# Reordering ScalarE's work in the attention layer of a two-layer decoder: exponentials in pairs, one sigmoid a step, other PSUM banks for the turned heads

## The diff under test

- ScalarE issues the Exps of units u and u + 1 together, ahead of the evictions of both units; evictions (`fox_evict`) and weight copies (`fox_hi`) are now separate calls, and the copies come last.
- Gate blocks are evicted by a plain Copy; one Sigmoid over both (128x1024), `gates`, follows in unit 14 of each step, with a semaphore of its own (`f_gate`) that VectorE's gating waits for.
- Turned heads leave bank 1 for banks of the dense blocks that are idle then (`TURN_BANKS`), with new waits on both sides.
- At the beginning the k block is evicted before the DMA of the forget bias; the second norm is taken by halves; the first k head is turned inside the last v block, the second q head inside the first dense half of unit 0, which now runs ahead of that unit's transposes.
- VectorE normalises a step's first two heads (`heads_out(s, 0)`) before the copy of unit 9's transposes.

```diff
-        TURN_ORDER = [[(0, 0), (1, 0), (0, 1), (1, 1)]] + [[(0, 0), (0, 1), (1, 0), (1, 1)]] * (GROUPS - 1)
+        TURN_ORDER = [(0, 0), (0, 1), (1, 0), (1, 1)]
         TURN_AT = {2: (0, 1, 1), 10: (1, 0, 0), 12: (1, 0, 1), 14: (1, 1, 0)}
+        TURN_BANKS = [(3, 7, 6, 7)] + [(6, 4, 5, 6)] * (GROUPS - 2) + [(6, 4, 5, 5)]
...
-            return 4 * s + TURN_ORDER[s].index((f, w)) + 1
+            return 4 * s + TURN_ORDER.index((f, w)) + 1
         def turn_of(s, u):
+            if (s, u) == (0, 0):
+                return 0, 1, 0
             if u not in TURN_AT:
...
-            return 3 if s == 0 and (f, w) != (1, 1) else 1
+            return TURN_BANKS[s][TURN_ORDER.index((f, w))]
...
-            def fox_dense(s, b):
+            def fox_evict(s, b):
                 n = 4 * L + 6 + 8 * s + b
                 g = s + 1
                 what, j, bank = dense_of(s, b)
                 act.wait_ge(pe_blk, n + 1)
-                if s < 0 and b > 2:
-                    hi_ahead(n // 4, n % 4)
                 if what == "g":
-                    S.activation(gs[:, j, :], ps[bank + j][:, :], ACT.Sigmoid).then_inc(fx_g, 1)
+                    S.activation(gs[:, j, :], ps[bank + j][:, :], ACT.Copy).then_inc(fx_g, 1)
                 elif what in "qk" and j:
...
                                      ps[bank + i][:, :].rearrange("p (t v) -> p t v", v=GW), ACT.Copy).then_inc(fx_v, 1)
-                if s >= 0:
-                    hi_ahead(n // 4, n % 4)
+            def fox_hi(s, b):
+                n = 4 * L + 6 + 8 * s + b
+                hi_ahead(n // 4, n % 4)
+            def exponents(s, u):
+                n, c = P * (unit(u)[1] + 1), UNITS * s + u
+                act.wait_ge(s_ns, c + 1)
+                if c >= 2:
+                    act.wait_ge(s_tr, c - 1)
+                S.activation(prob[:, u % 2, 0:n], scr[u % 2][:, 0:n], ACT.Exp, scale=-1.0,
+                             bias=small[:, c:c + 1], accum_out=den[:, c:c + 1]).then_inc(s_p, 1)
+            def gates(s):
+                act.wait_ge(fx_g, 2 * s + 2)
+                S.activation(gs[:, :, :], gs[:, :, :], ACT.Sigmoid).then_inc(f_gate, 1)
...
             hi_ahead(L, 0)
-            fox_dense(-1, 3)
+            fox_hi(-1, 3)
+            fox_evict(-1, 3)
             act.wait_ge(f_pe, 1)
...
             act.wait_ge(ac, 2)
             S.activation(gs[:, 0, :], gs[:, 0, :], ACT.Ln, bias=1.0).then_inc(f_ln, 1)
-            fox_dense(-1, 4)
-            fox_dense(-1, 5)
+            fox_evict(-1, 5)
             act.wait_ge(f_out, 1)
             act.dma_start(fscr, gs[0:HEADS, 1, :]).then_inc(f_dram, 16)
-            S.activation(small[:, 63:64], mhalf[:, 0:1], ACT.Exp)
+            fox_hi(-1, 4)
             act.wait_ge(f_dram, 16)
             forget(0)
-            fox_dense(-1, 6)
+            fox_hi(-1, 5)
+            S.activation(small[:, 63:64], mhalf[:, 0:1], ACT.Exp)
             turned_out(0, 0, 0)
-            fox_dense(-1, 7)
-            turned_out(0, 1, 0)
             turned_out(0, 0, 1)
+            fox_hi(-1, 6)
+            fox_evict(-1, 7)
             for s in range(GROUPS):
...
                         act.wait_ge(s_ns, UNITS * s)
                     forget(s + 1)
-                for u in range(UNITS):
-                    n, c = P * (unit(u)[1] + 1), UNITS * s + u
-                    act.wait_ge(s_ns, c + 1)
-                    if c >= 2:
-                        act.wait_ge(s_tr, c - 1)
-                    S.activation(prob[:, u % 2, 0:n], scr[u % 2][:, 0:n], ACT.Exp, scale=-1.0,
-                                 bias=small[:, c:c + 1], accum_out=den[:, c:c + 1]).then_inc(s_p, 1)
-                    if s and u == 1:
-                        y_upper(s - 1)
-                    if turn_of(s, u):
-                        turned_out(*turn_of(s, u))
-                    for s_, b in ended(s, u, FENDS):
-                        fox_dense(s_, b)
+                for u in range(0, UNITS, 2):
+                    exponents(s, u)
+                    exponents(s, u + 1)
+                    for v in (u, u + 1):
+                        dense = [(-1, 7)] if s == v == 0 else ended(s, v, FENDS)
+                        for s_, b in ended(s, v, FENDS):
+                            fox_evict(s_, b)
+                        if v == UNITS - 2:
+                            gates(s)
+                        if turn_of(s, v):
+                            turned_out(*turn_of(s, v))
+                        if s and v == 0:
+                            y_upper(s - 1)
+                        for s_, b in dense:
+                            fox_hi(s_, b)
             y_upper(GROUPS - 1)
...
                 for w in range(2):
-                    root(f_var, 2 * s + w + 1, 16, f_rst, 16 * w)
+                    for i in range(2):
+                        root(f_var, 4 * s + 2 * w + i + 1, 8, f_rst, 16 * w + 8 * i)
             for n in (3, 4):
...
                         pe.wait_ge(*((fx_g, 2 * s) if s else (fx_q, 2)))
+                        if s:
+                            pe.wait_ge(f_lo, turns_done(s, 1, 0))
                     elif what == "k":
                         pe.wait_ge(*((fx_v, 2 * g) if s else (fx_q, 4)))
+                        pe.wait_ge(f_lo, turns_done(s, 1, 1))
                     elif s == GROUPS - 1:
                         pe.wait_ge(fx_v, 2 * g)
+                    elif what == "g":
+                        pe.wait_ge(fx_q, 4 * g + 2)
                     else:
-                        pe.wait_ge(fx_q, 4 * g + (2 if what == "g" else 4))
+                        pe.wait_ge(fx_q, 4 * g + 4)
+                        pe.wait_ge(f_lo, turns_done(g, 0, 0))
                 if what == "g":
...
                 pe.wait_ge(f_nrm, 4 * s + 2 * w + 2)
-                if turns_done(s, f, w) > 1:
+                if s:
                     pe.wait_ge(f_lo, turns_done(s, f, w) - 1)
+                    if (f, w) == (0, 0):
+                        pe.wait_ge(fx_q, 4 * s + 4)
+                    elif (f, w) == (0, 1):
+                        pe.wait_ge(fx_g, 2 * s - 1)
+                    elif (f, w) == (1, 0):
+                        pe.wait_ge(fx_g, 2 * s)
+                    elif s < GROUPS - 1:
+                        pe.wait_ge(fx_v, 2 * s + 2)
+                elif f and w:
+                    pe.wait_ge(f_lo, 2)
                 for t in range(TT):
...
-            def transposes(s, u, turns):
+            def transposes(s, u):
                 c = UNITS * s + u
...
                 else:
                     pe.wait_ge(fx_v, 2)
-                if turns:
-                    pe.wait_ge(f_lo, turns)
                 if s and u == 1:
...
             for i in range(12, 16):
-                fox_half(-1, i)
+                fox_half(-1, i, (lambda: turn(0, 0, 1)) if i == 15 else None)
                 if i == 13:
                     turn(0, 0, 0)
-            turn(0, 1, 0)
-            turn(0, 0, 1)
             pe.wait_ge(f_out, 1)
             scores(0, 0)
-            done = turns = 0
+            done = 0
             for s in range(GROUPS):
...
                     elif u % 2 and s + 1 < GROUPS:
                         scores(s + 1, 0)
-                    transposes(s, u, turns)
                     between = None
                     if turn_of(s, u):
-                        turns = turns_done(*turn_of(s, u))
                         def between():
-                            pe.wait_ge(s_pt, UNITS * s + u + 1)
                             turn(*turn_of(s, u))
                     elif s and u == 0:
                         def between():
                             turn_o(s - 1, UNITS * s + 1)
-                    for i in FHALVES[s][u]:
+                    if s == u == 0:
+                        fox_half(0, 0, between)
+                    transposes(s, u)
+                    for i in FHALVES[s][u] if s or u else ():
                         fox_half(s, i, between)
...
                                     op=ALU.add).then_inc(fss, 1)
-                dve.wait_ge(fss, 4 * g + 2 * w + 2)
-                V.tensor_scalar(ssq[:, 16 * w:16 * w + 16], ssq[:, 16 * w:16 * w + 16], 1.0 / DH, EPS,
-                                ALU.mult, ALU.add).then_inc(f_var, 1)
+                    dve.wait_ge(fss, 4 * g + 2 * w + i + 1)
+                    at = slice(16 * w + 8 * i, 16 * w + 8 * i + 8)
+                    V.tensor_scalar(ssq[:, at], ssq[:, at], 1.0 / DH, EPS, ALU.mult, ALU.add).then_inc(f_var, 1)
             def normed(g, w):
-                dve.wait_ge(f_rst, 2 * g + w + 1)
                 for i in range(2):
+                    dve.wait_ge(f_rst, 4 * g + 2 * w + i + 1)
                     v = qkt[w][:, 2 * i:2 * i + 2, :].rearrange("p t (a d) -> p (t a) d", d=DH)
...
                     dve.wait_ge(ot_tr, 2 * s + f + 1)
-                    dve.wait_ge(fx_g, 2 * s + 2)
+                    dve.wait_ge(f_gate, s + 1)
```

(12 more changed lines are left out.)

## The program it belongs to

```python
def fox_mixer(h, w_in, b_f, qn_w, kn_w, w_out):
    B, S, _ = h.shape
    H, dh, blk = FOX_HEADS, FOX_HEAD_DIM, FOX_BLOCK      # 16, 64, 128
    proj = h @ w_in
    q, k, v, g, fz = jnp.split(proj, [D_MODEL, 2 * D_MODEL, 3 * D_MODEL, 4 * D_MODEL], axis=-1)
    q = rmsnorm(q.reshape(B, S, H, dh), qn_w).transpose(0, 2, 1, 3)
    k = rmsnorm(k.reshape(B, S, H, dh), kn_w).transpose(0, 2, 1, 3)
    v = v.reshape(B, S, H, dh).transpose(0, 2, 1, 3)
    logf = jax.nn.log_sigmoid(fz.astype(jnp.float32) + b_f.astype(jnp.float32))
    F = jnp.cumsum(logf, axis=1).transpose(0, 2, 1)
    ...
    def block(bi):
        ...
        s = jnp.einsum('bhqd,bhkd->bhqk', qb, k).astype(jnp.float32) * scale
        s = s + (Fq[..., :, None] - F[..., None, :])
        s = jnp.where(kpos[None, :] <= qpos[:, None], s, -jnp.inf)
        p = jax.nn.softmax(s, axis=-1)
        return jnp.einsum('bhqk,bhkd->bhqd', p.astype(v.dtype), v)

    o = lax.map(block, jnp.arange(S // blk))
    o = o.transpose(1, 0, 3, 2, 4).reshape(B, S, D_MODEL)
    o = o * jax.nn.sigmoid(g)
    return o @ w_out
```

## Baseline

| | |
|---|---|
| time, median of 3 runs | 1474.58 us (1471.47 to 1475.01) |
| time of the profiled execution, its span | 1476.3 us, 1474.5 us |
| TensorE matmul busy | 1399.3 us (95%) |
| VectorE busy | 774.9 us (53%) |
| ScalarE busy | 501.6 us (34%) |
| chain that ended last, by engine | TensorE 87%, VectorE 6%, ScalarE 4%, issue 2% |
| ScalarE's table loads in that chain, lines 526 and 587 | 1% each |

### One profiled run, no edit

The page is one execution under the profiler, slowest core; times in us unless marked ns, Lnnn a source line. Parts: engine busy times, 40 slices in busy tenths (PEclk is TensorE's granted clock), DMA queues, the critical chain, the costliest instruction groups (busy, mean ns, idle before and its releaser), DMA issues.

```text
span 1474.5 us, 21837 instructions
## 1 busy us (share of the span) xinstructions
PE 1399.3 (95%) x8152; PEld 1217.8 (83%) x8152; DVE 774.9 (53%) x1348; ACT 501.6 (34%) x771; POOL 162.5 (11%) x199
## 2 busy tenths in 40 slices
PE   2899999999999999999998898998999999999997
PEld 2688988989988888888997797987899888888887
DVE  7865757565775556653464454454466433244323
ACT  3423232413443223332253444444344322133220
POOL 8242415050000000000020101010000000000000
PEclk9899999999999999999999999999999999999999
DMA  9243334322365446542232121211023322323221
GB/s 374 100 167 130 116 115 140 119 72 58 106 243 179 171 180 230 189 170 85 73 105 97 57 87 58 86 51 51 29 86 101 100 86 85 108 92 99 88 69 58
DMA packets 47224, 169.95 MB, mean 115 GB/s; under 512 B 5025, under 2 KB 7201, under 8 KB 46385
## 3 DMA queue, kind: packets, MB, share of 16 engines
q1 hardware_dynamic: 46544, 164.73, 32.7%
q10 hardware_dynamic: 608, 4.23, 0.7%
HBM read 166.81 MB, written 2.13 MB: 115 GB/s over the span
## 4 chain that ended last, share of the span: by engine, by line
PE 87%; DVE 6%; ACT 4%; issue 2%; DMA 1%; POOL 0%; POOLq 0%; DVEq 0%; ACTq 0%; SPq 0%
PE bank L704 21%; PE bank L705 21%; PE bank L706 21%; PE bank L795 3%; PE bank L797 3%; PE bank L796 3%; PE bank L870 3%; PE bank L1066 2%; PE bank L1052 1%; PE bank L889 1%; PE bank L1034 1%; DVE modf L1262 1%; ACT whi L346 1%; ACT L587 1%; ACT L526 1%
## 5 line engine op out<-in xcount | busy, mean ns | idle before, releaser
L346 ACT ACTIVATE whi<-raw 128x1024 fp32r<-128x1024 f32 x204 | 215.2, 1055 | 267.7 <-PE bank L706 252.2
L1223 DVE TENSOR_TENSOR wlo<-raw,whi 128x1024 fp32r<-128x1024 f32 x204 | 251.4, 1246 | 17.1 <-ACT whi L346 17.1
L648 POOL TENSOR_TENSOR rst<-ssq,mhalf 128x2 f32<-128x2 f32 (+3 forms) x21 | 39.8, 1893 | 1166.7 <-DVE ssq L1171 954.2
L1471 DVE TENSOR_TENSOR scr<-scr 128x512 f32<-128x512 f32 x64 | 44.3, 692 | 124.9 <-ACT scr L494 124.9
L704 PE MATMUL bank<-h1hi,whi 128*128 128x512 f32 (+1 forms) x288 | 107.4, 373 | 0.8 <-DVE h1lo L1203 0.7
L704 PE MATMUL bank<-h3hi,whi 128*128 128x512 f32 (+1 forms) x288 | 107.5, 373 | 0.7 <-DVE h3lo L1203 0.6
L705 PE MATMUL bank<-h1lo,whi 128*128 128x512 f32 (+1 forms) x288 | 107.4, 373 | 0.0
L705 PE MATMUL bank<-h3lo,whi 128*128 128x512 f32 (+1 forms) x288 | 107.1, 372 | 0.0
L706 PE MATMUL bank<-h3hi,wlo 128*128 128x512 f32 (+1 forms) x288 | 107.1, 372 | 0.0
L704 PE MATMUL bank<-a1hi,whi 128*128 128x512 f32 (+1 forms) x288 | 106.6, 370 | 0.0
L705 PE MATMUL bank<-a1lo,whi 128*128 128x512 f32 (+1 forms) x288 | 106.5, 370 | 0.0
(11 more groups left out here) (249 smaller groups left out, 3161.0 us busy)
## 6 DMA issues: line engine op xcount, KB each, us to landing
raw<-stream SPq DMA_DIRECT2D x208, 512.0 KB, 4.1
mring<-mod_rows SPq DMA_DIRECT2D x80, 512.0 KB, 3.5
modf<-mod_rows SPq DMA_DIRECT2D x8, 1024.0 KB, 18.0
fb<-negf ACTq DMA_DIRECT2D x4, 1024.0 KB, 5.7
x<-x_t SPq DMA_DIRECT2D x2, 1024.0 KB, 7.9
out_t<-x SPq DMA_DIRECT2D x8, 256.0 KB, 2.2
cb<-c_row SPq DMA_DIRECT2D x1, 512.0 KB, 4.5
wf<-w_forget SPq DMA_DIRECT2D x1, 512.0 KB, 5.7
```

Of the source, the lines that this page charges most:

```text
L346: S.activation(whi[:, j, :], raw[:, j, :], ACT.Copy).then_inc(w_hi, 1)
L648: G.tensor_tensor(rst[:, at:at + n], ssq[:, at:at + n], mhalf[:, 0:n], ALU.pow).then_inc(done, 1)
L1223: V.tensor_tensor(wlo[:, j, :], raw[:, j, :], whi[:, j, :].bitcast(F32), ALU.subtract).then_inc(w_lo, 1)
L1471: V.tensor_tensor(scr[j % 2][:, :], scr[j % 2][:, :], scr[j % 2][:, :], ALU.mult).then_inc(ff_sq, 1)
```

## Forecast, written ahead of the run

TensorE bounds the attention layer and, where idle, waits for ScalarE. Waits 19, clock 8 and beginning 5 make 32 us, less about 1 for new waits: 1474.6 - 31 = 1443.6 us; predicted 1443 us, range 1434 to 1458.

## On the chip

The edit saved 2.7% of the run time.

The changed kernel takes 1435.12 us, median of 4 runs (1432.29 to 1437.01); the kernel before takes 1474.8 us beside it (1471.47 to 1476.32). The ratio is 0.9734, 95% interval 0.9713 to 0.9755: faster by 39.7 us. The profiled execution took 1434.17 us, its span is 1432.4 us.

The account below looks back on a forecast made before the run.

Parts of the forecast that it names:

- The direction: Whole kernel: faster by over 0.3% at chance 0.91, within 0.3% at 0.05, slower at 0.04.
- The waits in the steps: Attention layer, transposes of probabilities waiting for an Exp: 18 to 21 us of 21.3 us gone, 19 in the sum.
- four steps with two Sigmoids each make eight: Attention steps: matched the eight transpose waits for an Exp, 21.3 us in all, to eight Sigmoids.
- about 1 more: Beginning of attention: dense half ahead of the first transposes takes about 1 us of 5.8 us idle.
- The clock: TensorE in attention: about 10 us lost over 250 us and 3.5 over 25 us; 8 counted as given back.
- The beginning: Attention's start: 4 of 4.9 us of turned-head waits gone, about 1 us more from the dense half; 5 us.
- New waits: At turned heads and at the Sigmoid of a step's end: about 1 us lost.
- The case for slower: 12 later turns and blocks behind them each wait 3.2 us, clock falling: over 40 us, about 1484 us; slower 0.04.
- What brings the waits down: Attention steps: paired Exps ahead of evictions and Sigmoid, one pair of table loads a step instead of two; 18 to 21 us.
- load, copy, load back: One wait's chain before the Exp: 1.28 us Sigmoid table load, 1.05 us weight copy, 1.28 us load back to Exp.

## Afterwards

### Why the prediction was right, and which steps of it were off

**The main cause of the gain** is the order of ScalarE's work, which no longer puts a gate's Sigmoid and its two table loads between TensorE and the Exp that it waits for. Seven such waits, 20.4 us, fell to none, and TensorE's granted clock over the steps (800 to 1050 us) rose from 0.96 to 1.00, another 10 us: together some 30 of the 39.7 us. With the pairs of Exps alone, put into the kernel before, the time fell by 27.1 us to 1446.6 us. Another 8.1 us are the new beginning, read between two marks of the traces.

**The direction, the time and what bounds the layer: right.** I forecast 1443 us, range 1434 to 1458; measured were 1435.1 us. That TensorE bounds the layer and idles for ScalarE's Exp held, and the idle time that I named was the time that was gained.

**The waits in the steps: right, a little too small.** I took 19 of 21.3 us as gone; all went, and TensorE's idle time in the 250 us fell from 21.6 to 0.7 us. But "four steps with two Sigmoids each make eight" was a wrong reading that came out by chance: seven waits, 20.4 us, stand behind Sigmoids, the eighth Sigmoid left none, and the eighth wait, 0.95 us, belongs to the beginning, where I counted it once more, as "about 1 more" for the dense half ahead of the first transposes.

**The clock: the mis-sized term.** I counted 8 us as given back, because part of the low clock should fall in idle time. In the steps hardly any did: the clock was low in the busy stretches behind the waits (0.70 over 5.75 us, all of them busy, behind the wait that ended at 910.25 us), so the 10 us counted whole. At the beginning the reason held for a part: of the 8.1 us won there, 5.6 us were idle time, which leaves some 2.5 of the 3.5 us for the clock. The term was about 13 us, which is also what the 39.7 us measured leave beside 20.9 + 5.6 us of idle time. These 5 us too little, 2 us too little for the waits and 1 us of new waits that did not come make up the 8 us by which the forecast was too high.

**The beginning: right in idle time.** I forecast 5 us; TensorE's idle time between 775 and 800 us fell from 5.8 to 0.2 us.

**New waits: 1 us forecast, hardly any seen.** No wait of the steps for a turned head or an eviction in the new banks shows in the trace, and with the heads of the last three groups back in bank 1 the kernel took 1434.1 us against 1435.1 us: no cost or gain of the banks shows. The case for slower, waits at every later turn, did not arise.

**What brings the waits down: partly wrong.** I put it down to the pairs of Exps and to one pair of table loads a step instead of two. The pairs do bring it; the number of loads does not matter beside them: with two Sigmoids a step put back, 16 loads in the steps instead of 7, the kernel took 1434.1 us, no more than the changed kernel. And I overlooked that the change also swaps the eviction with the turned head, so that a finished gate block no longer stands behind a head that TensorE has yet to turn. In the kernel before, ScalarE stood idle (7.95 us in one place) until TensorE had turned a head in the middle of the unit, and only then loaded the Sigmoid's table for a gate block that was already done. With that swap alone, in the kernel before, the seven waits fell from 20.4 to 7.0 us and the time by 22.3 us to 1451.4 us. With the pairs and the single Sigmoid both undone the changed kernel still took 1443.7 us, which is the 1451.4 us of the swap less the 8.1 us of the beginning, to within half a microsecond. So the wait that I read as load, copy, load back began one instruction earlier, with the turned head, and two reorderings, each nearly enough by itself, were made at once.

**What stays open.** How the 8 us of the beginning share out among the earlier k eviction, the norms by halves and the dense half ahead of the first transposes was not tried. The pairs alone (1446.6 us) less the beginning would be 1438.5 us, 3.4 us above the changed kernel; what makes up that rest was not tried either. One Sigmoid a step without pairs (1442.2 us) against two without pairs (1443.7 us) is not told apart by their runs, 1439.9 to 1444.4 and 1443.0 to 1447.2 us.

### What to carry to other kernels

Where a chain of waits ends in an in-order engine, read that engine's own timeline back past the first busy instruction: an idle gap of several us there, ended by something unrelated to the work behind it, says that the order of the queue is the fault and not the cost of the instructions. Put what the bounding engine needs next (here the Exps) first, then what is already finished (the eviction), and last what still waits for the bounding engine. Count table loads only where they stand in that chain. And match each wait in the trace with its cause one by one: a count that agrees, eight and eight, can hide that one wait has another cause.

### What the runs showed of the hardware that was not expected

**In the steps the clock fell behind most of the long waits and behind none of the short ones.** In the kernel before TensorE waited 3.05 us for an Exp until 910.25 us, and the granted clock of the next 5.75 us was 0.70, so half of full speed in part of it. The two stretches, the wait and what follows it:

```profile
907.00:910.25 3.25, 0.20 (x2) 0.02 (x3) 0.56 (x3) 3.22 (x6) 0.00 (x0) 1.00 0.13 53
910.25:916.00 5.75, 5.75 (x25) 4.83 (x26) 2.32 (x7) 0.55 (x2) 0.00 (x0) 0.70 0.01 3
```

In the chain, dense matmuls that followed each other by 0.23 or 0.24 us follow by 0.43 us from 911.39 us on, the 1.2 GHz level in place of 2.4 GHz (start us, us, what):

```profile
911.15 0.24 PE bank L706
911.39 0.43 PE bank L704
```

Of the seven waits in the steps of the kernel before, all four of 3.05 us and one of 2.72 us were followed by a low clock (0.53 to 0.74 over the next 6 us or so); two of 2.73 and 2.74 us were not (1.00), and neither was one of 2.53 us in the changed kernel with the pairs undone. So the length of a wait alone does not tell. With seven waits of 0.8 to 1.2 us in their place the steps' clock was 1.00. Shortening the waits without removing them thus gave back the whole of the steps' clock: the swap alone won 22.3 us by taking 13.3 us of waits.

**A table load does not wait with its activation.** With the swap alone in the kernel before, the load at 830.62 us ran at once, and ScalarE then sat idle for 1.40 us until the Sigmoid's block was done. The load cost that chain nothing: it ran in time that ScalarE would have stood idle in.

**The load's price is the load alone.** Every group of loads in the steps shows a mean of 1283 ns, and the Exp at 847.12 us begins 0.02 us after its load ends. The Trainium skill, in "ScalarE: Activation LUTs", section "What ACT_TABLE_LOAD costs", gives the same 1283 ns and adds some 1380 ns of draining to every switch. The trace agrees on the first; of the second nothing shows between the weight copy, which ends at 845.80 us, the load at 845.82 us and the Exp.
